# Two small groups of TensorE matmuls, the sums of squares, are set later in the engine's order

## The edit

The planned time of `zc` moves from 5.5 to 9.0 us behind the end of its `b` block, and that of `Z` from 1.5 to 4.0 us behind the end of `M`. Both are planned times only: what changes on the chip is the place of these matmuls in TensorE's list, and the place of all that the plan files behind them (`r2`, `OC`, `OA`, `hc`, `ha` and the norm ahead of the MLP).

```diff
         elif kind == "b":
             self.put("dve", end + 0.4, "c2", *key)
             self.put("act", end + 3.2, "cy", *key)
-            self.later(end + 5.5, 0.3, "zc", *key)
+            self.later(end + 9.0, 0.3, "zc", *key)
...
         elif kind == "M":
             self.put("act", end + 0.1, "oq", *key)
             self.put("dve", end + 0.1, "ya", *key)
-            self.later(end + 1.5, 0.3, "Z", *key)
+            self.later(end + 4.0, 0.3, "Z", *key)
```

## What the kernel has to compute

```python
def prompt_mixer(xn, w_in, conv_w, sinks, table):
    b, c, u, q, k, v = in_projection(xn, w_in)
    uc = c * u
    up = jnp.pad(uc, ((0, 0), (CONV_W - 1, 0), (0, 0)))
    y_conv = b * causal_conv(up, conv_w, L)
    ...
    o_f = sink_attention(qf, kf, vf, bias, sinks, valid[:, None, None])
    ...
def merge(y_conv, y_attn, g_conv, g_attn, w_out):
    return jnp.concatenate([rms_norm(y_conv, g_conv), rms_norm(y_attn, g_attn)], axis=-1) @ w_out

def sq_relu_mlp(x, w_up, w_down):
    h = jax.nn.relu(x @ w_up)
    return (h * h) @ w_down
...
hp = hp + merge(yc, ya, norm_conv_out[l], norm_attn_out[l], w_out[l])
hp = hp + sq_relu_mlp(rms_norm(hp, norm_mlp[l]), w_up[l], w_down[l])
```

## Where the time went without the edit

| | before |
|---|---|
| time, median | 3194.66 us |
| time of the profiled execution | 3195.05 us |
| its span on the slowest core (core 1) | 3193.2 us |
| spans of the 8 cores | 3140.4 to 3193.2 us |
| mean granted TensorE clock, core 1 | 0.968 |
| TensorE matmul busy | 2792.3 us (87%) |
| VectorE busy | 1796.0 us (56%) |
| ScalarE busy | 1146.7 us (36%) |
| DMA, mean | 151 GB/s |

### One profiled run, no edit

One profiled execution on the slowest core, in us unless ns is written; L12 is line 12 of the kernel. 1 busy time (PEld: TensorE's weight loads), 2 busy tenths in 40 slices (PEclk: granted clock), 3 DMA queues, 4 the chain that ended last, 5 costly groups with the idle time before them and its releaser, 6 DMA issues.

```text
span 3193.2 us, 51394 instructions; the slowest of 8 cores (3140.4 to 3193.2 us)
## 1 busy us (share of the span) xinstructions
PE 2792.3 (87%) x15314; PEld 1274.0 (40%) x15314; DVE 1796.0 (56%) x3090; ACT 1146.7 (36%) x2987; POOL 254.8 (8%) x485
## 2 busy tenths in 40 slices
PE   0468685887799999999999999999999999999997
PEld 0234332333334444444434344444444344444544
DVE  0556363464375656657474756656575757565543
ACT  0333241242243434343443434343434434343322
POOL 1000010000100001000101000000001000000001
PEclk9879897998899999999999999999999999999999
DMA  9318999669945555556555455556555455554545
GB/s 179 69 29 134 128 216 104 136 153 152 210 115 162 156 139 167 145 160 161 180 132 188 124 136 164 151 161 160 168 157 186 128 162 150 154 162 134 168 146 224
DMA packets 361863, 482.80 MB, mean 151 GB/s; under 512 B 297848, under 2 KB 299488, under 8 KB 324608
## 3 DMA queue, kind: packets, MB, share of 16 engines
q0 software_dynamic: 69104, 403.67, 43.2%
q1 hardware_dynamic: 292496, 75.84, 17.6%
HBM read 407.65 MB, written 50.83 MB: 144 GB/s over the span
## 4 chain that ended last, share of the span: by engine, by line
PE 55%; DVE 16%; DMA 9%; issue 7%; ACT 7%; SPq 2%; another core or an unknown queue 2%; DVEq 1%; ACTq 0%; POOL 0%; POOLq 0%
PE p_bank L702 21%; PE p_bank L716 18%; PE p_bank L527 8%; DMA s_PT<-s_PP 5%; ACT p_SS L841 3%; DVE p_SS L990 3%; DVE s_stat L993 3%; DMA s_h1nT<-s_xb 3%; PE p_bank L680 3%; PE p_bank L689 2%; DVE s_tmp L975 2%; DVE s_PP L1010 2%; ACT s_xb L733 1%; DVE s_hidT L1047 1%
## 5 line engine op out<-in xcount | busy, mean ns | idle before, releaser
L702 PE MATMUL p_bank<-s_h1nT,s_ring 128*128 128x512 bf16 (+2 forms) x4352 | 951.1, 371 | 16.0 <-DVE s_xh L1028 9.5
L716 PE MATMUL p_bank<-s_ring,s_hidT 128*128 128x512 bf16 (+1 forms) x4160 | 934.6, 383 | 19.9 <-DVE s_xh L1057 16.6
L716 PEld LDWEIGHTS p_bank<-s_ring,s_hidT 128*128 128x128 bf16 (+1 forms) x4160 | 402.5, 99 | 500.4 <-issue 41.5
L702 PEld LDWEIGHTS p_bank<-s_h1nT,s_ring 128*128 128x128 bf16 x4352 | 407.2, 98 | 449.2 <-issue 28.6
L527 PE MATMUL p_bank<-s_xsT,s_WIN 128*128 128x512 bf16 (+2 forms) x2312 | 505.0, 373 | 14.5 <-DVE s_xh L1057 10.3
L1047 DVE TENSOR_TENSOR s_hidT<-s_rt 128x512 bf16<-128x512 f32 (+2 forms) x544 | 353.3, 660 | 257.4 <-ACT s_rt L875 255.7
L841 ACT ACTIVATE p_SS<-p_SS,s_stat 128x273 f32<-128x273 f32 (+1 forms) x520 | 238.6, 459 | 687.8 <-DVE s_stat L993 687.7
L875 ACT ACTIVATE s_rt<-p_bank 128x512 f32<-128x512 f32 (+2 forms) x544 | 305.3, 576 | 474.0 <-PE p_bank L702 418.9
L527 PEld LDWEIGHTS p_bank<-s_xsT,s_WIN 128*128 128x128 bf16 x2312 | 218.6, 99 | 255.4 <-issue 27.9
L733 ACT ACTIVATE s_xb<-s_xh 128x1024 bf16<-128x1024 f32 (+2 forms) x138 | 145.7, 1056 | 363.3 <-DVE s_xh L1057 197.0
L1057 DVE TENSOR_TENSOR s_xh<-p_bank,s_xh 128x512 f32<-128x512 f32 (+1 forms) x260 | 177.1, 684 | 163.3 <-PE p_bank L716 163.3
(11 more groups left out here) (114 smaller groups left out, 1753.5 us busy)
## 6 DMA issues: line engine op xcount, KB each, us to landing
s_ring<-w_s POOLq DMA_DIRECT2D x232, 1024.0 KB, 6.5
yp<-s_xh POOLq DMA_DIRECT2D x64, 512.0 KB, 5.0
s_stage<-xp POOLq DMA_DIRECT2D x58, 512.0 KB, 6.4
s_xh<-xp POOLq DMA_DIRECT2D x58, 512.0 KB, 7.7
s_ring<-wup POOLq DMA_DIRECT2D x20, 1024.0 KB, 14.2
s_ring<-wdn POOLq DMA_DIRECT2D x20, 1024.0 KB, 10.3
w_s<-s_ring POOLq DMA_DIRECT2D x16, 1024.0 KB, 14.0
s_WIN<-win POOLq DMA_DIRECT2D x6, 768.0 KB, 21.6
```

The lines of the kernel that those rows point to most:

```text
L702: ins = e.matmul(out[:, 0:T], lhsT=ring[n % 4][:, k, (f % 4) * 128:(f % 4) * 128 + 128], rhs=h1nT[:, k, 0:T], start=(k == 0), stop=(k == 7))
L716: ins = e.matmul(out[0:m, :], lhsT=hidT[:, f, s * 128:s * 128 + m], rhs=ring[(n + f // 8) % 4][:, f % 8, :], start=(f == 0), stop=(f == 15))
```

## Measured

New time over old: 1.0095, so slower.

The kernel took 3212.2 us (median of 7 executions, 3205.3 to 3224.9), against 3191.2 us for the kernel before on the same chip: a ratio of 1.0095, 95% interval 1.0076 to 1.0115. The change made it about 30 us slower by the ratio (0.0095 x 3191). Some executions on this chip have one half of the cores at a lower clock for a long stretch; the ratios leave these executions out, and the times of a stretch such cores.

What follows compares the result with a forecast made beforehand. TensorE was taken to set the pace overall, 87% busy, but to wait for VectorE's chain in the conv stage; 3195 - 11 = 3184 us was predicted, with a range of 3160 to 3201 us.

Steps and rivals of the forecast that it cites:

- the wait of the conv sums turns into wait for the probabilities: Conv stage of each panel: VectorE's list holds the pace, so most conv-sum wait moves to the probabilities' wait, already 62.9 us.
- a quarter of the 43.0 us: Conv stage of each panel: of TensorE's 43.0 us of waits before the conv sums, about 11 us is gained.
- the attention sums give nearly nothing: Of the 6.8 us of waits before the attention sums, mostly in the first panels, nearly nothing is gained.
- The way to the slower side that was named: Out-projection and adds move back, banks come free later, each of 65 tiles pays another 0.4 us: about 3220 us.

## Review

### Why the prediction was wrong

The main cause: the change (the sums of squares of the conv groups, the conv sums, and those of the attention, the attention sums, set later) gathered small waits of TensorE into long ones, and behind those the granted clock fell to its lower level (1.2 of 2.4 GHz). The loss lies in panels 5 to 15, counted from the start of the `V` block (the value projection, L562) of panel 5 to that of panel 16, as the mean of the 8 cores: 1964.4 us in place of 1936.6, 27.8 us more. There are 13.5 falls of 3.4 us per core there in place of 1.0, and in panel 7 on core 0 the 16 matmuls behind one took 5.31 us in place of 3.63. Half of the additional 43.3 us at the lower level, 21.7 us, is lost work by this count. The other 6 us are about what panels 12 to 15 lost besides: there a panel without a fall is 1.4 us longer as well (median of nine). With eight matmuls whose sums nobody reads put into the two long waits of each panel, ahead of the sixth and the tenth pair of score matmuls, the falls all but vanish (7.9 us at the lower level), and the stretch took 1949.4 us, as the kernel before did with the same eight (1950.5 us).

- **That TensorE doesn't pace the conv stage, and the wait of the conv sums turns into wait for the probabilities: right in panels 5 to 11.** In panel 7 on core 0, VectorE ends the products of two conv groups 7.19 us apart before and after, and the sixth pair of score matmuls begins 39.58 us behind the `V` block in both. Over panels 5 to 15 of that core, the conv sums lost their 30.9 us of waiting, and the scores went from 27.1 to 78.2 us. In panels 12 to 15 that pair begins 0.8 us later than before (39.21 us in place of 38.38 in panel 12): the new planned times also changed the order of VectorE's own list there, which the prediction did not count.
- **That a quarter of the 43.0 us is gained and nothing is lost: wrong, and this is the step that failed.** It took a wait to cost its own length wherever it stands, and put the cost of gathering waits at nothing. Before, the wait was split over the conv sums (1.65, 0.93 and 0.52 us in panel 7 on core 0) and the sixth scores (0.73 us), with matmuls between, and the clock stayed at its upper level. After, 2.41 us of it stood in one piece ahead of the sixth scores, and on the 8 cores the clock fell behind 58 of 88 such waits. A panel of 5 to 11 with one fall is 1.6 us longer than before and one with two 3.5 us (medians of 22 and 32); the two without a fall are as long as before. With the conv sums moved alone, one such wait of 2.41 us passed without a fall, and the 16 matmuls behind it took 3.63 us: the fall makes the cost, not the wait.
- **That the attention sums give nearly nothing: mis-sized in panel 0.** That panel went from 100.5 to 93.5 us, and with the attention sums moved alone to 94.1 us; with the conv sums alone it stayed at 100.5. On core 0 the wait of the attention sums there fell from 6.1 to 1.7 us, and a wait of 7.7 us for a transpose is gone, since an out-projection, moved back with the attention sum, now fills it. These 7 us were gained as real time, and the falls took three times as much.
- **The way to the slower side that was named, that banks come free later behind the out-projection: not what happened.** The waits of the up-projection for the adds of the out-projection (L702 behind L1028) were 7.4 us in panels 5 to 15 on core 0 before, and 3.8 after. That the time came out near the 3220 us of this way is luck.

Each part alone made no difference that could be measured in the whole: 1.001 of the time before (0.9984 to 1.0037) with the conv sums, 0.9996 (0.9969 to 1.0022) with the attention sums, +11.9 and +6.1 us in panels 5 to 15. Together they made 27.8 us, and more falls (13.5 per core) than the two alone (8.2 and 2.9).

On the clock, the Trainium skill's page "TensorE: Matmul & The Clock Gate" (section "What's actually happening") says that the gate has a throttled and a full state and goes by how busy the engine has been. The trace agrees: the clock records of the kernel before and of the kernel after hold 1.0 and 0.5 of full speed and nothing between, and the falls came behind waits.

What stays open: the runs did not show what decides whether a wait brings a fall. In the kernel after, 30 of the 88 waits of 2.41 us or more ahead of the sixth scores passed without one, and 1.89 us ahead of the tenth brought one. Of the 1.4 us in panels 12 to 15, 0.8 us is the later start of the sixth scores; the rest was not traced to its cause.

### What to carry to other kernels

Where an engine waits for another engine's chain, moving one wait out of its way can only show the next one on the same chain; compare the start of the next dependent instruction before you count a gain. Small waits between matmuls can be worth keeping, and a gathered one can cost more than its length (here 1.7 us more, behind waits of 2.41 us that the clock fell behind): look at the granted clock and at the duration of the block behind the longest waits, not only at the sum of the waits.

### What the runs showed of the hardware

- The clock fell in the middle of dense matmuls, behind waits of TensorE: in panels 5 to 15 of the kernel after, behind 53 of 80 waits of 2.41 us and 5 of 8 of 2.73 us ahead of the sixth score pair. The length of the wait doesn't decide alone: in the kernel before, 5 of the 8 falls of all cores stand behind a wait of 1.65 us at a conv sum in panel 7, while only one of the 43 waits of 1.7 to 2.0 us ahead of the tenth score pair brought a fall.
- Unread matmuls in a wait hold the clock, but aren't always free. Eight of 128x384 (1.46 us by the trace) in each of two waits per panel cost the kernel before 13.9 us over 11 panels: 9.9 us in panels 12 to 15, 5.5 us in panels 6 and 10 and nothing in the rest. In the kernel after they cut the time at the lower level from 46.7 to 7.9 us per core.
